# Attention of a diffusion trunk: scores of narrow maps in two alternating bank pairs and transposes split by bank, against one home for the scores, one place for the transposes and copies ahead of the exponentials

## The chip, the cores and the metric

The kernel runs on one core of one Trainium2 chip. The metric is the device time of one launch in microseconds (us), as the median of several runs. The engines of a core that are named below: PE (TensorE, matmuls and transposes), ACT (ScalarE), DVE (VectorE), POOL (GpSimd), SP (SyncE, which only issues DMAs here). PSUM is the accumulator memory that PE writes, ACT and DVE read: 8 banks of 512 float32 columns on 128 partitions.

## The reference, cut to what matters

Two layers (DEPTH = 2) run over 512 latent tokens and 128 context tokens, 640 in all, width 1024. Each layer projects to q, k and v, attends in three head groups, projects out, and then runs a mixture of 16,384 single-neuron experts (128 experts for each token), which gathers most of the bytes of the kernel.

```python
s_lat = einsum(q_row, k_blk) * scale + bias        # group A: 6 heads, a window of the grid, plus context keys
p = softmax(concatenate([s_lat, s_ctx]))
o = einsum(p_lat, v_blk) + einsum(p_ctx, v_ctx)
pd = softmax(s[:, :, 0]) - lam * softmax(s[:, :, 1])   # group B: 4 heads, two maps each
# group C: 6 query heads, 2 key heads, plain softmax over latent and context keys
```

## The kernel before

A **map** is the score matrix of one head for one block of 128 query tokens. There are NMAP = 100 maps in a layer: 30 of group A, then 40 of B, then 30 of C. Each is 128 rows by `width(m)` columns: in A 384, 512, 512, 384 and 128 for the token blocks t = 0 to 4, in B and C 640 for t = 0 to 3 and 128 for t = 4 (context tokens). An **item** is what is multiplied with v: one map in A and C, two mixed maps in B. A **unit** is two items, the two heads `hh` = 0 and 1 that share a 128-row output. Every engine walks over the NPAIR = 50 **pairs** of maps (2k, 2k+1), each in its own program order, and the engines meet through semaphores. In A and C a pair is a whole unit; in B it is one item, and two pairs make a unit.

In iteration k of `attention`:

- PE computes the scores of pair k (L610 to L617), multiplies the probabilities of pair k-2 with v into the columns `O_AT` of bank 5 where a unit ends there (L635), transposes the probabilities of pair k-1 in blocks of 128x128 (L653), and then runs one tile of the modulation matmul of later use (`mod_tile`, L531), 32 tiles in iterations 2 to 33.
- DVE adds the bias (A only, L1155), takes each map's row maximum (L1156), then the reciprocals of the row sums (L1161), and in B mixes the two maps (L1168).
- ACT does the exponential of each map with its row sum (L844, an ACTIVATE and a short ACTIVATION_READ_ACCUMULATOR), copies the finished output from bank 5 (L850, semaphore `o_evac`), and copies the transposed probabilities from PSUM to `probT` (L859, semaphore `pt_done`). After every eighth modulation tile it copies their sum (`mod_copy`, L786, 2 rows of 1024), and PE's first tile of the next eight waits for that.
- POOL scales the probabilities (L1415), in B only the second map of each item.
- SP loads weight blocks of 512 KB into a ring of four.

Before the change ACT's order in iteration k is: exponential of map 2k, output copy of pair k-2, exponential of map 2k+1, both copies of pair k-1, modulation copy.

The scores of map x of a pair lie at bank 2x. Where a pair is narrow (`narrow(k)`: at most 512 columns, so one bank) the homes alternate between bank 2x and 2x+1, and `score_free` then lets the scores of pair k start when the exponentials of pair k-2 are done. Otherwise they wait for those of pair k-1.

The transposes of head 0 lie in bank 4 and the first 128 columns of bank 5; those of head 1, when wide, in the last 128 columns of bank 5 and bank 6, rotated so that the last block lies in bank 5, and when narrow in bank 6 alone. `turn_order` puts all blocks outside bank 5 first, and only the first block inside it waits for `o_evac`.

Of the kernel before, what the change touches and what calls it, by code (L numbers as in the profile page):

```python
# [27 lines left out]
ACT = mybir.ActivationFunctionType  # L28
AX_X = mybir.AxisListType.X

P = 128
# [91 lines left out]
def width(m):  # L123
    return span(m)[1] + NCTX
# [3 lines left out]
NMAP, NITEM, NUNIT = len(MAPS), len(ITEMS), len(UNITS)  # L128
NPAIR = NMAP // 2
MOD_PAIR = 2  # L130
O_AT = 5 * 512 + 192
BY_LAST = {it["last"]: i for i, it in enumerate(ITEMS)}
UNIT_BY_LAST = {ITEMS[u["last"]]["last"]: i for i, u in enumerate(UNITS)}
# [3 lines left out]
    return [BY_LAST[n] for n in (2 * k, 2 * k + 1) if n in BY_LAST] if 0 <= k < NPAIR else []  # L137


def turn_wide(i):  # L140
    return width(ITEMS[i]) == TOK
# [18 lines left out]
def narrow(k):  # L160
    return width(MAPS[2 * k]) <= 512
# [12 lines left out]


def pair_unit(k):
    return UNIT_BY_LAST.get(2 * k + 1) if 0 <= k < NPAIR else None
# [47 lines left out]
def build(nc, a):  # L225
    with ExitStack() as ctx:
# [106 lines left out]
        def score(k, x):  # L333
            return flat[:, 512 * score_home(k, x):512 * score_home(k, x) + TOK]

        def con(name, p=P):
            return const[0:p, CO[name]:CO[name] + dict(CONSTS)[name]]
# [136 lines left out]
        def _(pe):  # L474
# [119 lines left out]
            def attention(l):  # L594
# [3 lines left out]
                for k in range(NPAIR + 2):  # L598
                    n = 2 * k
                    if k < NPAIR:  # L600
                        if score_free(k) is not None:
                            pe.wait_ge(exp_done, NMAP * l + 2 * score_free(k) + 2)
                        two = [(MAPS[n + x], score(k, x)) for x in range(2)]
                        last = [None, None]
                        for lat in range(2 if MAPS[n]["t"] < TT - 1 else 1):
                            for x, (m, ps) in enumerate(two):
                                kp, kn, t = m["kp"], m["kn"], m["t"]
                                q = qk[kp:kp + kn, m["q"], t * P:(t + 1) * P]
                                if t == TT - 1:
                                    last[x] = pe.matmul(ps[:, 0:NCTX], q, qk[kp:kp + kn, m["k"], NLAT:TOK],  # L610
                                                        start=True, stop=True)
                                elif lat == 0:
                                    at_, nk = span(m)
                                    pe.matmul(ps[:, 0:nk], q, qk[kp:kp + kn, m["k"], at_:at_ + nk], start=True, stop=True)  # L614
                                else:
                                    nk = span(m)[1]
                                    last[x] = pe.matmul(ps[:, nk:nk + NCTX], q, kc[kp:kp + kn, m["cc"], :], start=True,  # L617
                                                        stop=True)
                        for x in range(2):
                            last[x].then_inc(score_done, 1)  # L620
                    if k == 0:
                        spread_sum()
                    u = pair_unit(k - 2)
                    if u is not None:
                        it = ITEMS[UNITS[u]["last"]]
                        pe.wait_ge(pt_done, NITEM * l + UNITS[u]["last"] + 1)
                        if u >= 1:
                            pe.wait_ge(o_evac, NUNIT * l + u)
                        nb = width(it) // P
                        i0 = UNITS[u]["last"] - 1  # L630
                        for b in range(nb):
                            for hh in range(2):
                                vs = slice(it["vcol"] - 64 + 64 * hh, it["vcol"] + 64 * hh)
                                v = vc[:, vs] if nb > 1 and b == nb - 1 else vN[:, span(it)[0] // P + b, vs]
                                last = pe.matmul(flat[64 * hh:64 * hh + 64, O_AT:O_AT + P], v,  # L635
                                                 probT[:, u % 2, hh, turn_place(i0 + hh, b) * P:(turn_place(i0 + hh, b) + 1) * P],
                                                 start=(b == 0), stop=(b == nb - 1))
                        last.then_inc(pv_done, 1)
                    turned = pair_items(k - 1)
                    for i in turned:  # L640
                        it = ITEMS[i]
                        if it["kind"] == "B":
                            pe.wait_ge(mixed, NMIXED * l + MIXED[i] + 1)
                        else:
                            pe.wait_ge(scaled, NSCALED * l + SCALED[it["last"]] + 1)
                    if turned and turned[0] > 0:
                        pe.wait_ge(pt_done, NITEM * l + turned[0])
                    inner, outer = turn_order(turned)
                    for i, b in inner + outer:
# [5 lines left out]
                        if b == width(ITEMS[i]) // P - 1:  # L655
# [105 lines left out]
        def _(act):  # L761
# [72 lines left out]
            def attention(l):  # L834
                for k in range(NPAIR + 2):
                    u = pair_unit(k - 2)
                    for x in range(2):
                        if k < NPAIR:
                            n = 2 * k + x
                            w = width(MAPS[n])  # L840
                            act.wait_ge(max_done, NMAP * l + n + 1)
                            if n >= NPROB:
                                act.wait_ge(tr_done, NITEM * l + MAPS[n - NPROB]["item"] + 1)
                            act.activation(prob[:, n % NPROB, 0:w], score(k, x)[:, 0:w], ACT.Exp,  # L844
                                           bias=stat[:, 0, n % NPROB:n % NPROB + 1],
                                           accum_out=stat[:, 1, n % NPROB:n % NPROB + 1]).then_inc(exp_done, 1)
                        if x == 0 and u is not None:
                            act.wait_ge(pv_done, NUNIT * l + u + 1)
                            tok = slice(UNITS[u]["t"] * P, (UNITS[u]["t"] + 1) * P)
                            act.activation(oT[:, UNITS[u]["chunk"], tok], flat[:, O_AT:O_AT + P],  # L850
                                           ACT.Copy).then_inc(o_evac, 1)
                    turned = pair_items(k - 1)
                    for i in turned:
                        it = ITEMS[i]
                        w = width(it)
                        act.wait_ge(tr_done, NITEM * l + (turned[-1] if turn_wide(i) else i) + 1)
                        if it["unit"] >= 2:
                            act.wait_ge(pv_done, NUNIT * l + it["unit"] - 1)
                        act.activation(probT[:, it["unit"] % 2, it["hh"], 0:w], flat[:, turn_at(i):turn_at(i) + w],  # L859
                                       ACT.Copy).then_inc(pt_done, 1)  # L860
# [99 lines left out]
        def _(dve):  # L960
# [170 lines left out]
            def attention(l):  # L1131
# [14 lines left out]
                for k in range(NPAIR):  # L1146
                    for n in (2 * k, 2 * k + 1):
                        m = MAPS[n]
                        ps = score(k, n % 2)
# [396 lines left out]
```

## Time and profile before

| | |
|---|---|
| median of 3 runs | 4831.26 us (4826.46 to 4834.68) |
| the profiled execution | 4826.46 us |
| its span, first to last instruction | 4824.7 us |
| mean granted TensorE clock | 0.942 of full speed |
| PE, DVE, ACT, POOL busy | 75%, 58%, 29%, 29% of the span |
| attention, from the third pair's scores to the last output copy | 217.1 us in each layer |

The span holds two layers, each with a stretch of attention; the long stretches between are the gathered experts. Busy shares of the whole span say little of the stretch at hand, so windows and the order in time of the attention stretches are read. In a timeline row the columns are start (us), duration (us), engine, line and operation, operands, count of merged instructions, and in brackets the idle time before it with what ended it. PE's merged rows overlap the next by the pipeline's tail. PEclk is the granted clock, 1.00 for 2.4 GHz and 0.50 for 1.2 GHz.

### The profile page before, as it was taken

What the parts mean: (1) busy time and instruction counts of PE and PEld (TensorE: products, weight loads), DVE (VectorE), ACT (ScalarE), POOL (GpSimd) and SP (SyncE); (2) the same over time, 40 slices, a digit from 0 to 9 for tenths busy, and PEclk for the clock granted to TensorE, in tenths of its full rate; (3) what the DMA queues carried; (4) which work ended last, traced back from release to release, by engine and by line L of the source; (5) the groups of instructions that cost most, each with busy time, mean ns of one, the idle gap of its engine ahead of it and who ended that gap; (6) DMA issues with size and microseconds to landing.
All of it is one profiled execution on the core that took longest, in us unless ns stands there. A gap on an engine that the chain in (4) does not pass through costs nothing.

```text
span 4824.7 us, 42367 instructions
## 1 busy us (share of the span) xinstructions
PE 3626.3 (75%) x14116; PEld 1662.8 (34%) x14116; DVE 2813.4 (58%) x6028; ACT 1422.5 (29%) x4223; POOL 1380.4 (29%) x1475
## 2 busy tenths in 40 slices
PE   5788786777777777777768877957777777777776
PEld 2464453222322322232236443522222222222222
DVE  3544566756756756654454546577467576575544
ACT  2235332222222232222221452222222322222222
POOL 1012001333433333433310220033334334333332
PEclk7898998999999999999989898989999999999999
DMA  4122116999999999999921311179999999999996
GB/s 174 49 90 76 44 62 259 422 417 422 403 419 412 404 417 405 422 402 412 422 88 49 103 53 53 36 325 411 419 418 403 421 411 417 405 421 408 420 419 293
DMA packets 213531, 1460.20 MB, mean 303 GB/s; under 512 B 23936, under 2 KB 24192, under 8 KB 48448
## 3 DMA queue, kind: packets, MB, share of 16 engines
q0 software_dynamic: 185952, 1355.11, 68.0%
q1 hardware_dynamic: 27360, 102.39, 6.5%
q8 instruction: 111, 1.82, 0.2%
q14 instruction: 108, 0.88, 0.0%
HBM read 1453.21 MB, written 4.19 MB: 302 GB/s over the span
## 4 chain that ended last, share of the span: by engine, by line
DMA 38%; PE 37%; DVE 13%; ACT 6%; issue 4%; POOL 1%; SPq 0%; DVEq 0%; ACTq 0%; POOLq 0%
DMA hT<-expert_dram,work 19%; DMA work<-expert_dram,work 19%; PE psum L736 17%; PE psum L520 10%; DVE hT L1323 3%; DVE work L1323 3%; ACT work L939 2%; PE psum L586 2%; DVE work L1061 1%; PE psum L614 1%; ACT work L929 1%; PE psum L556 1%; DVE stat L1156 1%; PE psum L531 1%; PE psum L635 1%
## 5 line engine op out<-in xcount | busy, mean ns | idle before, releaser
L736 PE MATMUL psum<-work 128*128 128x512 f32 x3416 | 1606.2, 615 | 532.8 <-ACT work L939 532.5
L1323 DVE SCALAR_TENSOR_TENSOR work<-work,psum 128x1024 f32<-128x1024 f32 x854 | 1041.1, 1220 | 824.4 <-DMA work<-expert_dram,work 823.1
L1380 POOL DMA_INDIRECT work<-expert_dram,work x854 | 827.4, 969 | 1464.8 <-PE psum L736 1292.8
L736 PEld LDWEIGHTS psum<-work 128*128 128x128 f32 x3416 | 627.5, 193 | 1500.9 <-ACT work L939 861.7
L736 PE MATMUL psum<-hT,work 128*128 128x512 f32 x1704 | 814.2, 622 | 330.5 <-ACT work L939 330.3
L929 ACT ACTIVATE work<-work,xinv 128x2 f32<-128x2 f32 x640 | 189.1, 295 | 2352.5 <-DVE work L1323 1552.3
L1323 DVE SCALAR_TENSOR_TENSOR hT<-hT,psum 128x1024 f32<-128x1024 f32 x426 | 519.5, 1220 | 430.6 <-DMA hT<-expert_dram,work 430.3
L1380 POOL DMA_INDIRECT hT<-expert_dram,work x426 | 411.4, 966 | 848.6 <-PE psum L736 677.8
L736 PEld LDWEIGHTS psum<-hT,work 128*128 128x128 f32 x1704 | 316.0, 195 | 822.8 <-ACT work L939 500.6
L520 PE MATMUL psum<-hT,split 128*128 128x128 f16 (+1 forms) x2880 | 434.0, 312 | 51.8 <-DVE hT L1096 51.8
L939 ACT ACTIVATE work<-const,work 128x128 f32<-128x128 f32 x1280 | 433.9, 386 | 0.0
L520 PEld LDWEIGHTS psum<-hT,split 128*128 128x128 f16 x2880 | 232.8, 101 | 256.6 <-issue 69.1
L933 ACT ACTIVATE work<-work 128x1 f32<-128x1 f32 x1280 | 307.1, 287 | 20.8
L1010 DVE SCALAR_TENSOR_TENSOR split<-ring,bscale,split 128x1024 f16<-128x1024 f32 x88 | 112.8, 1282 | 200.6 <-ACT split L773 200.0
L844 ACT ACTIVATE work<-psum,stat 128x640 f32<-128x640 f32 (+3 forms) x200 | 133.7, 669 | 192.8 <-DVE stat L1156 191.6
L1156 DVE TENSOR_REDUCE stat<-psum 128x1 f32<-128x640 f32 (+3 forms) x200 | 126.7, 665 | 66.9 <-PE psum L617 58.2
L531 PE MATMUL psum<-ring,cT 128*2 128x512 f32 x384 | 113.2, 686 | 42.4 <-DMA ring<-w_mod_dram 25.6
L520 PE MATMUL psum<-work,split 128*128 128x512 f16 (+1 forms) x768 | 115.2, 311 | 26.1 <-DVE work L1181 26.1
L1404 POOL DMA_DIRECT2D out_kT<-work x6 | 4.1, 687 | 447.8 <-ACT work L823 447.8
L1415 POOL TENSOR_SCALAR work<-work,stat 128x640 f32<-128x640 f32 (+3 forms) x120 | 77.8, 648 | 168.1 <-DVE stat L1161 164.8
L773 ACT ACTIVATE split<-ring,bscale 128x1024 f16<-128x1024 f32 x88 | 100.3, 1140 | 82.2 <-DVE bscale L1001 82.1
L653 PE MATMUL psum<-const,work 128*128 128x128 f32 x600 | 99.2, 302 | 25.1 <-ACT hT L850 12.6
(152 smaller groups left out, 2689.2 us busy)
## 6 DMA issues: line engine op xcount, KB each, us to landing
ring<-w_mod_dram SPq DMA_DIRECT2D x96, 512.0 KB, 3.6
ring<-w_in_dram SPq DMA_DIRECT2D x40, 512.0 KB, 3.5
ring<-w_query_dram SPq DMA_DIRECT2D x32, 512.0 KB, 3.5
work<-expert_dram,work POOLq DMA_INDIRECT x854, 8.4
ring<-w_out_dram SPq DMA_DIRECT2D x16, 512.0 KB, 3.5
hT<-expert_dram,work POOLq DMA_INDIRECT x426, 8.4
work<-rpb_dram POOLq DMA_DIRECT2D x2, 2688.0 KB, 14.2
xT<-xT_dram SPq DMA_DIRECT2D x1, 2560.0 KB, 11.7
```

Source lines behind the costliest of these rows:

```text
L520: last = pe.matmul(out[:, lo:hi_], w[:, i, k, :], x[:, j, k, lo:hi_], start=(s == 0 and n == 0), stop=(s == KC - 1 and n == 2))
L531: last = pe.matmul(psum[32 * x:32 * x + 2, mod_home(l, c)[0], :], cT[:, k, :], ringx[:, n % RING, 512 * x:512 * x + 512], start=(k == 0), ...
L736: last = pe.matmul(out[:, cols_], diag[:, n % NDIAG, :], rows[n % NBUF][:, D + 512 * half:D + 512 * half + 512], start=(s == 0), stop=(s = ...
L773: act.activation(split[:, b % RING, 0], ring[:, n % RING], ACT.Copy, scale=bscale[:, b % RING:b % RING + 1]).then_inc(high_done, 1)
L844: act.activation(prob[:, n % NPROB, 0:w], score(k, x)[:, 0:w], ACT.Exp, bias=stat[:, 0, n % NPROB:n % NPROB + 1], accum_out=stat[:, 1, n % ...
L929: act.activation(act_out[:, s:s + 2], act_in[:, s:s + 2], ACT.Gelu_apprx_tanh, scale=xinv[:]).then_inc(gelu_done, 1)
L933: act.activation(coef[:, s + k:s + k + 1], act_out[:, s + k:s + k + 1], ACT.Copy, scale=weight[:, t % 2, s + k:s + k + 1]).then_inc(coef_d ...
L939: act.activation(diag[:, (n + k) % NDIAG, :], con("ident"), ACT.Copy, scale=coef[:, s + k:s + k + 1]).then_inc(diag_done, 1)
L1010: dve.scalar_tensor_tensor(sp_[:, 1, :], ring[:, (j + nb) % RING].rearrange("p c m -> p (c m)"), bscale[:, one(j)], sp_[:, 0, :], ALU.mult ...
L1156: dve.tensor_reduce(stat[:, 0, n % NPROB:n % NPROB + 1], ps[:, 0:width(m)], AX_X, ALU.max, negate=True).then_inc(max_done, 1)
L1323: dve.scalar_tensor_tensor(u, u, 1.0, pair[t % 2], ALU.mult, ALU.mult, accum_out=act_in[:, s:s + 1]).then_inc(dot_done, 1)
L1380: pool.indirect_dma_start(rows[n % NBUF], None, a[f"expert{l}"], bass.IndirectOffsetOnAxis(expert[:, t % 2, s:s + 1], 0)).then_inc(row_in[ ...
```

## The change

The two alternating homes go: every pair's scores lie in banks 0/1 and 2/3, and wait for both exponentials of the pair before. The transposes of head 1 always start in the last 128 columns of bank 5. PE waits for the output copy ahead of the first transpose of an iteration. Where a pair has two items, one block of head 1 (the one in bank 5) comes first, then all of head 0 (its bank 5 block first if there is one), then the rest of head 1. ACT's order in iteration k becomes: output copy of pair k-2, modulation copy, copy of the first item of pair k-1, exponential of map 2k, copy of the second item, exponential of map 2k+1. The number and shapes of the instructions stay.

```diff
+T_AT = (4 * 512, 5 * 512 + 384)
 O_AT = 5 * 512 + 192
-def turn_at(i):
-    return 4 * 512 if ITEMS[i]["hh"] == 0 else 5 * 512 + 384 if turn_wide(i) else 6 * 512
-def turn_place(i, b):
-    return (b + 1) % TT if ITEMS[i]["hh"] and turn_wide(i) else b
+def turn_blocks(i):
+    n = width(ITEMS[i]) // P
+    order = list(range(n))
+    return order[TT - 1:] + order[:TT - 1] if ITEMS[i]["hh"] == 0 else order
 def turn_order(items):
-    inner = [(i, b) for i in items for b in range(min(width(ITEMS[i]) // P, TT - 1))]
-    return inner, [(i, TT - 1) for i in items if turn_wide(i)]
-def score_home(k, x):
-    return 2 * x + (k % 2 if narrow(k) else 0)
-def score_free(k):
-    if k == 0 or (k == 1 and narrow(0) and narrow(1)):
-        return None
-    return k - 2 if narrow(k) and narrow(k - 1) else k - 1
+    if len(items) == 2:
+        i, j = items
+        if len(turn_blocks(j)) > 1:
+            return [(j, 0)] + [(i, b) for b in turn_blocks(i)] + [(j, b) for b in turn_blocks(j)[1:]]
+    return [(i, b) for i in items for b in turn_blocks(i)]
...
                     if k < NPAIR:
-                        if score_free(k) is not None:
-                            pe.wait_ge(exp_done, NMAP * l + 2 * score_free(k) + 2)
-                        two = [(MAPS[n + x], score(k, x)) for x in range(2)]
+                        if k > 0:
+                            pe.wait_ge(exp_done, NMAP * l + n)
+                        two = [(MAPS[n + x], pair[x]) for x in range(2)]
...
-                    inner, outer = turn_order(turned)
-                    for i, b in inner + outer:
-                        if (i, b) in outer[:1] and u is not None:
-                            pe.wait_ge(o_evac, NUNIT * l + u + 1)
-                        at_ = turn_at(i) + turn_place(i, b) * P
+                    if turned and u is not None:
+                        pe.wait_ge(o_evac, NUNIT * l + u + 1)
+                    for i, b in turn_order(turned):
+                        at_ = T_AT[ITEMS[i]["hh"]] + b * P
...
             def attention(l):
                 for k in range(NPAIR + 2):
                     u = pair_unit(k - 2)
+                    if u is not None:
+                        act.wait_ge(pv_done, NUNIT * l + u + 1)
+                        tok = slice(UNITS[u]["t"] * P, (UNITS[u]["t"] + 1) * P)
+                        act.activation(oT[:, UNITS[u]["chunk"], tok], flat[:, O_AT:O_AT + P],
+                                       ACT.Copy).then_inc(o_evac, 1)
+                    j = k - 1 - MOD_PAIR
+                    if 0 <= j < MOD_LATE and j % KC == KC - 1:
+                        mod_copy(l, FIRST_CHUNK + j // KC)
+                    turned = pair_items(k - 1)
                     for x in range(2):
+                        if x < len(turned):
+                            i = turned[x]
+                            ...
+                            act.wait_ge(tr_done, NITEM * l + i + 1)
+                            ...
+                            act.activation(probT[:, it["unit"] % 2, it["hh"], 0:w], flat[:, T_AT[it["hh"]]:T_AT[it["hh"]] + w],
+                                           ACT.Copy).then_inc(pt_done, 1)
                         if k < NPAIR:
...
-                            act.activation(prob[:, n % NPROB, 0:w], score(k, x)[:, 0:w], ACT.Exp,
+                            act.activation(prob[:, n % NPROB, 0:w], pair[x][:, 0:w], ACT.Exp,
...
-                        if x == 0 and u is not None:
-                            act.wait_ge(pv_done, NUNIT * l + u + 1)
-                            ...
-                    turned = pair_items(k - 1)
-                    for i in turned:
-                        ...
-                        act.wait_ge(tr_done, NITEM * l + (turned[-1] if turn_wide(i) else i) + 1)
-                        ...
-                    j = k - 1 - MOD_PAIR
-                    if 0 <= j < MOD_LATE and j % KC == KC - 1:
-                        mod_copy(l, FIRST_CHUNK + j // KC)
```

## Rows read from the trace of the kernel before

**Rows 1.** The page: the span, and the granted clock in 40 slices

```profile
span 4824.7 us, 42367 instructions
...
PEclk7898998999999999999989898989999999999999
```

**Rows 2.** Windows of attention: A, B, C of the first layer, then each layer whole

```profile
core 0: us, PE busy (x) PEld busy (x) DVE busy (x) ACT busy (x) POOL busy (x), PEclk, DMA share, GB/s
295.10:348.91 53.81, 48.70 (x392) 28.39 (x391) 26.56 (x75) 32.29 (x97) 16.37 (x28) 0.94 0.36 118
348.91:447.17 98.26, 80.62 (x487) 38.72 (x485) 47.46 (x99) 44.35 (x117) 15.31 (x19) 0.83 0.35 105
447.17:512.17 65.00, 52.78 (x491) 37.52 (x491) 26.66 (x63) 42.28 (x110) 21.79 (x31) 0.97 0.02 6
...
295.10:512.17 217.07, 182.10 (x1367) 104.63 (x1366) 100.68 (x236) 118.92 (x322) 53.47 (x78) 0.90 0.25 78
2667.26:2884.40 217.14, 182.18 (x1367) 104.67 (x1366) 100.67 (x236) 118.98 (x322) 53.47 (x78) 0.90 0.25 78
```

**Rows 3.** Timeline of one wide pair of group C

```profile
459.54 0.21 ACT L844 ACTIVATION_READ_ACCUMULATOR work<-psum,stat 128x1 f32 x1
459.64 1.30 ACT L859 ACTIVATE work<-psum 128x640 f32<-128x640 f32 x2
...
459.80 1.13 PE L614 MATMUL psum<-work 64*128 64x512 f32 x4 [0.20 <-ACT work L844]
...
461.08 1.31 PE L635 MATMUL psum<-work 128*64 128x128 f32 x20
...
462.04 0.79 ACT L844 ACTIVATE work<-psum,stat 128x640 f32<-128x640 f32 x1 [1.10 <-DVE stat L1156]
...
462.32 1.31 PE L653 MATMUL psum<-const,work 128*128 128x128 f32 x10
...
463.65 0.21 ACT L844 ACTIVATION_READ_ACCUMULATOR work<-psum,stat 128x1 f32 x1
```

**Rows 4.** Timeline of two wide pairs of group B

```profile
424.66 0.76 PE L653 MATMUL psum<-const,work 128*128 128x128 f32 x5 [0.30 <-DVE work L1168]
...
426.83 0.20 ACT L844 ACTIVATION_READ_ACCUMULATOR work<-psum,stat 128x1 f32 x1
...
428.24 0.88 DVE L1168 SCALAR_TENSOR_TENSOR work<-work,stat 128x640 f32<-128x640 f32 x1 [1.01 <-POOL work L1415]
...
430.68 0.27 ACT L850 ACTIVATE hT<-psum 128x128 f32<-128x128 f32 x1
...
431.51 0.21 ACT L844 ACTIVATION_READ_ACCUMULATOR work<-psum,stat 128x1 f32 x1
```

**Rows 5.** Timeline of group A: scores of 512 columns, exponential and copies

```profile
337.20 0.92 PE L614 MATMUL psum<-work 64*128 64x384 f32 x4
...
337.77 0.86 ACT L859 ACTIVATE work<-psum 128x384 f32<-128x384 f32 x2
...
337.95 0.39 PE L617 MATMUL psum<-work 64*128 64x128 f32 x4
...
339.69 0.69 ACT L844 ACTIVATE work<-psum,stat 128x512 f32<-128x512 f32 x1 [1.06 <-DVE stat L1156]
...
341.57 1.07 ACT L859 ACTIVATE work<-psum 128x512 f32<-128x512 f32 x2
```

**Rows 6.** Timeline where PE had stood idle, or ran at the lower clock

```profile
331.50 1.03 PE L531 MATMUL psum<-ring,cT 128*2 128x512 f32 x4 [3.04 <-ACT work L786]
332.46 1.65 PE L614 MATMUL psum<-work 64*128 64x384 f32 x4
...
359.14 2.08 PE L614 MATMUL psum<-work 32*128 32x512 f32 x4
...
361.58 1.33 PE L653 MATMUL psum<-const,work 128*128 128x128 f32 x5
...
367.07 2.40 PE L635 MATMUL psum<-work 128*64 128x128 f32 x20
...
404.57 1.13 PE L614 MATMUL psum<-work 32*128 32x512 f32 x4 [1.39 <-ACT work L844]
...
408.48 0.48 PE L653 MATMUL psum<-const,work 128*128 128x128 f32 x1 [1.16 <-ACT hT L850]
...
451.12 1.36 PE L614 MATMUL psum<-work 64*128 64x512 f32 x4 [2.34 <-ACT work L844]
```

More of the change, by code:

```diff
@@ L137, in pair_items, with turn_last @@
     return [BY_LAST[n] for n in (2 * k, 2 * k + 1) if n in BY_LAST] if 0 <= k < NPAIR else []
-def turn_wide(i):
-    return width(ITEMS[i]) == TOK
-def turn_at(i):
-    return 4 * 512 if ITEMS[i]["hh"] == 0 else 5 * 512 + 384 if turn_wide(i) else 6 * 512
-def turn_place(i, b):
-    return (b + 1) % TT if ITEMS[i]["hh"] and turn_wide(i) else b
-def turn_order(items):
-    inner = [(i, b) for i in items for b in range(min(width(ITEMS[i]) // P, TT - 1))]
-    return inner, [(i, TT - 1) for i in items if turn_wide(i)]
-def narrow(k):
-    return width(MAPS[2 * k]) <= 512
-def score_home(k, x):
-    return 2 * x + (k % 2 if narrow(k) else 0)
-def score_free(k):
-    if k == 0 or (k == 1 and narrow(0) and narrow(1)):
-        return None
-    return k - 2 if narrow(k) and narrow(k - 1) else k - 1
+def turn_blocks(i):
+    n = width(ITEMS[i]) // P
+    order = list(range(n))
+    return order[TT - 1:] + order[:TT - 1] if ITEMS[i]["hh"] == 0 else order
+def turn_last(i):
+    return turn_blocks(i)[-1]
+def turn_order(items):
+    if len(items) == 2:
[3 more added lines that the diff above has]
+    return [(i, b) for i in items for b in turn_blocks(i)]
 def pair_unit(k):
@@ L331, in mrow @@
             return work[32 * x:32 * x + 2, at_:at_ + 512]
-        def score(k, x):
-            return flat[:, 512 * score_home(k, x):512 * score_home(k, x) + TOK]
         def con(name, p=P):
@@ L629, in attention @@
                         nb = width(it) // P
-                        i0 = UNITS[u]["last"] - 1
                         for b in range(nb):
@@ L635, in attention @@
                                 last = pe.matmul(flat[64 * hh:64 * hh + 64, O_AT:O_AT + P], v,
-                                                 probT[:, u % 2, hh, turn_place(i0 + hh, b) * P:(turn_place(i0 + hh, b) + 1) * P],
+                                                 probT[:, u % 2, hh, b * P:(b + 1) * P],
                                                  start=(b == 0), stop=(b == nb - 1))
@@ L647, in attention @@
                         pe.wait_ge(pt_done, NITEM * l + turned[0])
[L648 to L652 removed]
+                    if turned and u is not None:
+                        pe.wait_ge(o_evac, NUNIT * l + u + 1)
+                    for i, b in turn_order(turned):
+                        at_ = T_AT[ITEMS[i]["hh"]] + b * P
                         last = pe.transpose(flat[:, at_:at_ + P],
                                             prob[:, ITEMS[i]["first"] % NPROB, b * P:(b + 1) * P], con("ident"))
[L655 removed]
+                        if b == turn_last(i):
                             last.then_inc(tr_done, 1)
@@ L836, in attention @@
                     u = pair_unit(k - 2)
-                    for x in range(2):
+                    if u is not None:
[7 more added lines that the diff above has]
+                    turned = pair_items(k - 1)
+                    for x in range(2):
+                        if x < len(turned):
+                            i = turned[x]
+                            it = ITEMS[i]
+                            w = width(it)
+                            act.wait_ge(tr_done, NITEM * l + i + 1)
+                            if it["unit"] >= 2:
+                                act.wait_ge(pv_done, NUNIT * l + it["unit"] - 1)
+                            act.activation(probT[:, it["unit"] % 2, it["hh"], 0:w], flat[:, T_AT[it["hh"]]:T_AT[it["hh"]] + w],
+                                           ACT.Copy).then_inc(pt_done, 1)
                         if k < NPAIR:
@@ L843, in attention @@
                                 act.wait_ge(tr_done, NITEM * l + MAPS[n - NPROB]["item"] + 1)
-                            act.activation(prob[:, n % NPROB, 0:w], score(k, x)[:, 0:w], ACT.Exp,
+                            act.activation(prob[:, n % NPROB, 0:w], pair[x][:, 0:w], ACT.Exp,
                                            bias=stat[:, 0, n % NPROB:n % NPROB + 1],
                                            accum_out=stat[:, 1, n % NPROB:n % NPROB + 1]).then_inc(exp_done, 1)
-                        if x == 0 and u is not None:
-                            act.wait_ge(pv_done, NUNIT * l + u + 1)
-                            tok = slice(UNITS[u]["t"] * P, (UNITS[u]["t"] + 1) * P)
-                            act.activation(oT[:, UNITS[u]["chunk"], tok], flat[:, O_AT:O_AT + P],
-                                           ACT.Copy).then_inc(o_evac, 1)
-                    turned = pair_items(k - 1)
-                    for i in turned:
-                        it = ITEMS[i]
-                        w = width(it)
-                        act.wait_ge(tr_done, NITEM * l + (turned[-1] if turn_wide(i) else i) + 1)
[L857 to L860, printed above, removed]
-                    j = k - 1 - MOD_PAIR
-                    if 0 <= j < MOD_LATE and j % KC == KC - 1:
-                        mod_copy(l, FIRST_CHUNK + j // KC)
                 act.wait_ge(o_evac, NUNIT * (l + 1))
@@ L1148, in attention @@
                         m = MAPS[n]
-                        ps = score(k, n % 2)
+                        ps = pair[n % 2]
                         lat = m["t"] < TT - 1
```

## The prediction, before the changed kernel was run

> **What bounds the kernel now.** I read the page first. Its span and its clock line [rows 1] say that the whole is 4824.7 us and that PE has mostly the full clock. The change touches attention alone, so I cut attention into windows [rows 2]: from the third pair's scores to the last output copy it takes 217.07 us in the first layer and 217.14 us in the second, 9% of the span together. Nothing of other stages runs beside it except 32 modulation tiles, and the next stage needs its last output, so a microsecond lost in it is a microsecond of the kernel. Of the first layer's 217 us, group A takes 53.8 (13 pairs), B 98.3 (20 pairs), C 65.0 (15 pairs and the tail).
>
> Then I read the order in time, to see which loop closes each pair. In C [rows 3] the exponential of the pair's second map ends at 459.54 + 0.21 = 459.75, the scores start 0.05 later, the first exponential at 462.04, and the next second exponential ends at 463.86: 4.11 us, all of it scores, row maximum, two exponentials. The product with v, the transposes and the copies lie beside it. In B [rows 4] the loop is 427.03 to 431.72, 4.69 us where a unit ends, and some 4.5 where none does: POOL's scaling, DVE's mix (ends at 429.12, 2.09 after the loop's start), row maximum, two exponentials. Again no transpose and no copy is in it. In A the double homes let the scores run a pair ahead, and PE itself is the bound (48.7 busy of 53.8 us [rows 2]).
>
> **The change part by part.** The instructions stay the same; only waits and order change. So all costs are in what ends last. I measure every pair from the end of the last exponential of the pair before (0) to its own.
>
> Pieces, all at the full clock. Scores of a wide pair hold PE for 461.08 - 459.80 = 1.28; product with v of 20 matmuls 1.31, transposes of 10 blocks 1.31 [rows 3]; 5 blocks 0.76, so a block is 0.11 and the pipeline's tail 0.22; output copy 0.27 [rows 4]. A hand-over between engines is 0.05 (459.75 to 459.80). On ACT a wide exponential holds the engine 0.78 and the last ends 0.11 later with its row sum; a copy of 640 columns holds it 0.60 (two take 1.30, a tail of 0.10 once). In A, scores hold PE 1.07, an exponential of 512 columns ACT 0.68, a copy 0.50 at 512 columns and 0.40 at 384 [rows 5].
>
> *Group C, wide pair with a wide one before and two before.* Now both exponentials of pair k wait behind the first copy of pair k-1 on ACT's in-order queue. That copy waits for the transposes, they wait for the output copy (`o_evac`), and that waits for the product, which follows the scores on PE. Step by step: scores 0.05 to 1.32; product done 2.63, seen 2.68; output copy to 2.95; transposes start 3.00; six blocks (one of head 1, five of head 0) are seen done at 3.00 + 0.22 + 6 x 0.11 + 0.05 = 3.93; then copy 0.60, exponential 0.78, copy 0.60, exponential 0.89: 6.8. Before: 4.11. Queued behind the waiting copy are both exponentials, and for them wait DVE's reciprocals, POOL's scaling and PE's next scores. The five kinds of pair of a C chunk come to 5.5, 5.9, 6.8, 6.8 and 5.1, 30.1 where before a chunk takes some 20.1. With the first pair after B at 4.0 and a tail of 3.4 (product, output copy, narrow transposes, copies, product, output copy) C takes 92.0 after the change, against 65.0: **+27.0**.
>
> *Group B.* Transposes wait for the mix at 2.09 anyway. Without a unit: start 2.15, seen done 2.97, copy 0.60 ahead of the first exponential, two exponentials 1.67: 5.2. With a unit: transposes start at 3.00, seen done 3.82, then the same 2.27: 6.1. The copy of 0.60 was behind the exponentials before and cost nothing; that cover is gone. Narrow pairs come to 4.4, 3.5 and, with a narrow one before, 4.0 and 5.2. A chunk of ten is 51.1, two are 102.2, the first pair after A adds 1.1, the modulation copies 0.15 three times, as each (1.17 us) runs beside the transposes and ends 0.1 to 0.2 after them: 103.7 against 98.3: **+5.4**. It is this little because B before holds stalls that go. Before, PE waits for the modulation copy behind exponentials and copies, with the next scores queued behind it: 3.04 us idle at 331.50 [rows 6], and the like twice in B. In the new order the copy lies right after the output copy.
>
> *Group A.* The lost double home puts the scores back behind the exponentials, and the copies put the rest on the loop too. For token blocks 0 to 4: 4.2, 4.9, 5.7, 5.4, 4.2, as for block 2: scores to 1.12, product of 12 to 2.05, output copy to 2.37, five transpose blocks seen done 3.19, copy 0.50, exponential 0.68, copy 0.50, last exponential 0.78. A chunk is 24.4. From the third pair on: 15.3 for the rest of the first chunk, 2.2 more for PE still at the lower clock there, 48.7 for two chunks: 66.2 against 53.8. The second pair can no longer be computed ahead: 3.1 more. **+15.5**.
>
> Sum of these: 47.9 a layer, 95.8 in all, if PE keeps the full clock.
>
> *The clock.* At the lower clock, 1.2 GHz, the same scores take PE 2.43 (359.14 to the end of what follows), the product 2.40 and five blocks 1.33 [rows 6]. All three would now be on the loop of C: 1.16 + 1.09 + 0.70 more for a wide pair, 9.7 instead of 6.8. What makes it fall: after 2.34 and 3.04 us of idle PE the scores run at 1.36 and 1.65 where 1.13 and 0.92 are usual; after a single gap of 1.39 they still take 1.13, but after several gaps in a row (1.39, then 1.16 at 408.48) one transpose takes 0.48 for 0.33 [rows 6]. Group B has this already, at a mean clock of 0.83, C hardly, at 0.97 [rows 2]. In the new order a C pair leaves PE idle from the last transpose (4.3) to the next scores (6.8): 2.5 us in four pairs of five. B leaves 1.3 after each modulation tile and up to 0.9 before the transposes. So I expect the clock to fall in most pairs of C, and to come back during the product: 1.16 for the scores and 0.2 of the product, in 12 pairs, 16 a layer. All of B at the lower clock would add 32.7 a layer (0.9 without a unit, 2.8 with one); I take half, as it was 34% low before and has more gaps now: 16. A keeps PE busy about 70% and I take nothing (bounds 0 and 30). **+32 a layer, +65 in all**; bounds 0 and 140 for B and C.
>
> The Trainium skill (TensorE: Matmul & The Clock Gate, "A second HAM failure mode: psum-queue depth-cycling") says that a PE which idles briefly between matmul groups while it cycles through PSUM makes the clock oscillate, and the rows at 451.12 and 408.48 agree. By it B and C would swing as I take it; without it the sum stops at +96.
>
> Other edits cost nothing: the order of blocks and the place of head 1 move no instruction's size, and SP's ring of weight blocks gets more time for each tile than before. POOL and DVE have slack (22 and 27 of 65 us in C).
>
> Sum: 4826.46 (the profiled execution; the median is 0.1% above it) + 95.8 + 65 = 4987; against the median 4992. I say 4989, 3.3% slower.
>
> **The rivals.**
> (1) PE keeps the full clock throughout: 4826.5 + 96 = 4922. For it: C before held 1.00 through gaps of about 1 us; against it, the rows after 2.34 and 3.04.
> (2) B and C stay low nearly all the time: 4826.5 + 96 + 140 = 5062. Against it: the work after 451.12 brought the clock back within one pair.
> (3) Transposes finish before the first exponential is due, and only the single home in A counts: 2 x 15.5 = 31: 4857. Against it: the exponential is due at 2.3 in C, and the transposes start at 3.0 behind the output copy.
> (4) Faster. The three stalls of each layer on the modulation copy go, with the low clock that follows them. B before is 98.3 where its warm pairs add to 86.8 (16 of 4.6, 4 of 3.3), so 11.5 go there and 2.9 in A: 29 in all, 4798. It decides if the first transposes of a pair are done 0.60 before the exponential is due, at 1.7 after the loop's start; my sum has them at 2.97 to 3.93.
> (5) No change: double homes are worth nothing and gain and loss cancel, 4826 to 4836. The Trainium skill (same page, "HAM oscillation — how this bites in real kernels") reports a matmul kernel to which PSUM double-buffering "gave no further gain"; there the second buffer would not be the loop, while here row 337.20's scores start before the exponentials of the pair before have ended.
>
> **How the numbers follow.** My forecast 0.62, (1) 0.17, (2) 0.10, (3) 0.05, (4) 0.03, (5) 0.03. Anything within 0.2% (10 us) a measurement of this kernel hardly tells from no change. Slower 0.94, same 0.03, faster 0.03. The range goes from a little under (1) to (2): 4905 to 5065, which leaves out (3) to (5) and the edges.
>
> **What would show it.** Right: C's wide pairs at 6.8 us or more from scores to scores, the first copy L859 directly ahead of the first exponential, and each waiting for PE L653; transposes waiting for L850; ACT's waits for DVE L1156 nearly gone; A some 66, B 104 to 120, C 92 to 110 us; PEclk of C under 0.9; no wait of PE for L786. Wrong: the first exponential waiting for the row maximum still, or C at 0.97 of the clock (then (1)). The least certain step is how often the clock falls.

## The result, and the profile after

The changed kernel takes 5008.02 us (median of 6 runs, 5000.28 to 5022.82) against 4832.76 us for the kernel before (6 runs): a ratio of 1.0362, 95% interval 1.034 to 1.0383. It is 175 us slower; 158 had been forecast (4989 against 4831, the median known then).

The profiled execution of the changed kernel took 4980.59 us, less than any of its timed runs, with a span of 4978.8, 154 more than before [rows 1]. Windows of the same stretches as [rows 2] come first, A, B and C of the first layer, then each layer's attention whole:

```profile
296.20:362.71 66.51, 48.26 (x391) 27.46 (x391) 27.30 (x73) 30.84 (x93) 15.39 (x26) 0.97 0.32 96
362.71:480.30 117.59, 85.64 (x486) 41.99 (x486) 47.19 (x100) 46.50 (x118) 15.77 (x20) 0.80 0.28 90
480.30:596.00 115.70, 76.68 (x491) 53.63 (x491) 26.67 (x63) 42.21 (x107) 21.90 (x31) 0.69 0.00 1
...
296.20:596.26 300.06, 210.58 (x1366) 123.09 (x1366) 101.15 (x234) 119.81 (x318) 53.06 (x77) 0.80 0.18 57
2746.93:3047.00 300.07, 213.78 (x1366) 121.73 (x1366) 101.51 (x234) 119.83 (x318) 53.08 (x77) 0.78 0.18 57
```

ACT, DVE and POOL do the same work in the same time as in [rows 2] (119.8 us of ACT against 118.9), and yet the stretch is 83.0 us longer: 300.06 against 217.07. To that come 3.1 us ahead of it, where the second pair's scores now wait. Two layers make 172, which is the timed difference within 3 us. The span's 154 is less because this one execution was 18 us shorter elsewhere: the stretch between the two attentions took 2135.5 us against 2142.9 and the one behind them 1931.8 against 1940.3, the gathered experts, which the change does not touch.

The order in time shows the new loop. A pair of group A with full clock (block 3, after block 2):

```profile
327.92 0.70 PE L596 MATMUL psum<-work 64*128 64x256 f32 x4 [1.23 <-ACT work L842]
...
329.92 0.28 ACT L820 ACTIVATE hT<-psum 128x128 f32<-128x128 f32 x1 [2.05 <-PE psum L616]
...
330.34 1.06 PE L633 MATMUL psum<-const,work 128*128 128x128 f32 x8 [0.47 <-ACT hT L820]
331.11 0.60 ACT L834 ACTIVATE work<-psum 128x512 f32<-128x512 f32 x1 [0.92 <-PE psum L633]
...
331.61 0.57 ACT L842 ACTIVATE work<-psum,stat 128x384 f32<-128x384 f32 x1
...
333.37 0.49 PE L592 MATMUL psum<-work 64*128 64x128 f32 x4 [1.01 <-ACT work L842]
```

Scores (L596), product, output copy (L820), transposes (L633), copy (L834), exponential (L842), copy, exponential, next scores: 333.37 - 327.92 = 5.45 us, and every step waits for the one before (left out between the rows: the product, the second copy and the second exponential). The exponential has no idle time in front of it; what waited for DVE's maximum in [rows 3] now waits in the copy for PE. A wide pair of C, with the clock down, against [rows 3]:

```profile
502.17 2.08 PE L596 MATMUL psum<-work 64*128 64x512 f32 x4 [2.50 <-ACT work L842]
...
504.60 2.40 PE L616 MATMUL psum<-work 128*64 128x128 f32 x20
...
507.05 0.28 ACT L820 ACTIVATE hT<-psum 128x128 f32<-128x128 f32 x1 [4.93 <-PE psum L616]
...
507.47 2.37 PE L633 MATMUL psum<-const,work 128*128 128x128 f32 x10 [0.47 <-ACT hT L820]
509.01 0.70 ACT L834 ACTIVATE work<-psum 128x640 f32<-128x640 f32 x1 [1.69 <-PE psum L633]
...
511.92 0.58 PE L592 MATMUL psum<-work 64*128 64x128 f32 x2 [2.09 <-ACT work L842]
```

9.75 us from scores to scores, where 4.11 was usual, and the matmuls take what they take at 1.2 GHz: 2.40 for the product of 20 instead of 1.31. For such a pair, all of it at the lower clock, the prediction's sum had 9.7.

The waits of the first layer's attention, after and then before (who waited for whom, us in total, times, longest):

```profile
ACT hT L820 <- PE psum L616: 113.3, 40, 4.9
...
ACT work L834 <- PE psum L633: 66.4, 45, 3.5
```

```profile
ACT work L844 <- DVE stat L1156: 87.3, 50, 5.3
```

ACT waited for DVE's maximum before, 87.3 us in all; now it waits for PE: for the product and for the transposes in a pair of A or C, for the transposes alone in a pair of B that ends no unit.

### The profile page after: what moved, and what is told of

It reads as the page before. It is cut to its first block, busy times and chain, and to the rows that moved or that the text cites. A ratio compares the mean times of both kernels' runs of the same rounds, so it can differ in the third digit from the quotient of the medians.

```text
span 4978.8 us, 42425 instructions
## 1 busy us (share of the span) xinstructions
PE 3670.4 (74%) x14116; PEld 1690.3 (34%) x14116; DVE 2815.9 (57%) x6028; ACT 1427.4 (29%) x4223; POOL 1387.5 (28%) x1475
## 4 chain that ended last, share of the span: by engine, by line
PE 39%; DMA 36%; DVE 12%; ACT 8%; issue 4%; POOL 0%; SPq 0%; ACTq 0%; DVEq 0%; POOLq 0%
DMA work<-expert_dram,work 26%; PE psum L716 17%; PE psum L502 10%; DMA hT<-expert_dram,work 10%; DVE work L1304 4%; ACT work L842 3%; PE psum L616 2%; PE psum L596 2%; PE psum L633 2%; ACT work L920 2%; PE psum L568 2%; DVE hT L1304 1%; DVE work L1042 1%; ACT work L910 1%; PE psum L538 1%
## 5 line engine op out<-in xcount | busy, mean ns | idle before, releaser
L716 PE MATMUL psum<-hT,work 128*128 128x512 f32 x1704 | 795.4, 610 | 306.5 <-ACT work L920 302.7
L991 DVE SCALAR_TENSOR_TENSOR split<-ring,bscale,split 128x1024 f16<-128x1024 f32 x88 | 112.8, 1282 | 199.6 <-ACT split L753 199.0
L596 PE MATMUL psum<-work 32*128 32x512 f32 (+3 forms) x320 | 111.0, 779 | 106.7 <-ACT work L842 104.8
L1142 DVE RECIPROCAL stat<-stat 128x1 f32<-128x1 f32 x200 | 32.8, 164 | 275.4 <-ACT work L842 275.4
L633 PE MATMUL psum<-const,work 128*128 128x128 f32 x600 | 105.4, 323 | 49.9 <-ACT hT L820 35.6
L842 ACT ACTIVATE work<-psum,stat 128x640 f32<-128x640 f32 (+3 forms) x200 | 133.5, 671 | 15.1 <-DVE stat L1137 15.1
```

What stands on the lines that cost most here:

```text
L633: last = pe.transpose(flat[:, at_:at_ + P], prob[:, ITEMS[i]["first"] % NPROB, b * P:(b + 1) * P], con("ident"))
L716: last = pe.matmul(out[:, cols_], diag[:, n % NDIAG, :], rows[n % NBUF][:, D + 512 * half:D + 512 * half + 512], start=(s == 0), stop=(s = ...
L842: act.activation(prob[:, n % NPROB, 0:w], pair[x][:, 0:w], ACT.Exp, bias=stat[:, 0, n % NPROB:n % NPROB + 1], accum_out=stat[:, 1, n % NPR ...
```

## The experiments

The first layer's stretches, from the same points as [rows 2], with "start" for the first scores to the third pair's and C up to the start of the last output copy:

| kernel | start | A | B | C | median us | ratio, 95% interval |
|---|---|---|---|---|---|---|
| before | 12.1 | 53.8 | 98.3 | 64.8 | 4832 | 1 |
| after | 15.2 | 66.5 | 117.6 | 115.7 | 5008 | 1.0362 (1.034 to 1.0383) |
| single_home | 15.2 | 57.4 | 98.3 | 64.7 | 4850 | 1.0034 (1.0015 to 1.0052) |
| act_order_only | 12.1 | 51.4 | 111.2 | 105.5 | 4938 | 1.0208 (1.0187 to 1.0229) |
| copies_last | 15.2 | 56.7 | 89.6 | 73.0 | 4847 | 1.0025 (1.0004 to 1.0045) |
| filler_in_c | 15.2 | 66.5 | 120.9 | 95.1 | 4969 | 1.0288 (1.0263 to 1.0312) |
| mod_copy_early | 12.1 | 49.8 | 94.9 | 64.7 | 4812 | 0.9971 (0.9952 to 0.9991) |
| mod_copy_late | 15.2 | 69.7 | 124.1 | 112.8 | 5015 | 1.039 (1.0352 to 1.0427) |
| evac_between | 15.2 | 65.8 | 90.9 | 71.4 | 4865 | 1.0062 (1.0037 to 1.0086) |

The stretches come from one profiled execution each; the medians are of 4 to 12 runs, and each ratio is against runs of before taken beside them (medians 4829 to 4833). A repeats within a kernel to 0.1 us between the layers, but B and C need not where the clock moves: 94.9 and 91.4 for B of mod_copy_early, 112.8 and 109.5 for C of mod_copy_late. A difference of 3 us in one B or C is no effect by itself.

**The single home alone.** On the kernel before:

```diff
-    return 2 * x + (k % 2 if narrow(k) else 0)
+    return 2 * x
...
-    return k - 2 if narrow(k) and narrow(k - 1) else k - 1
+    return None if k == 0 else k - 1
```

> The kernel before, with the alternating homes of narrow scores alone taken away: scores of map x always at bank 2x, and always behind the exponentials of the pair before. Theory (the loop scores, row maximum, two exponentials closes again in A, but transposes and copies stay beside it): a block-2 pair of A takes 4.5 us (scores seen at 1.2, bias and maximum 1.3, 1.2 more for the second map, its exponential 0.8), against 4.3 now; the second pair costs 2 us at the start of each layer; A +4 to +8 us a layer, B and C unchanged, in all +8 to +16 us (4839 to 4849). Rival (the double home is most of what the change lost): +31 us or more. Rival (double homes are worth nothing): 0.

4849.7 us, +0.34%. A +3.6 and the start +3.1 us a layer, B and C the same to 0.1 us: 13.3 us from the trace, 17.4 by the medians, just above the 8 to 16 that were expected; the start cost 3.1, not 2. The double home is worth something, so the rival that gives it nothing falls, but it is a tenth of the loss, not the rival's 31 us.

**ScalarE's order alone.** The kernel before with the changed ACT program, its own homes and its own place for the transposes:

```diff
+                    if u is not None:
+                        ... output copy
+                    ... modulation copy
                     for x in range(2):
+                        if x < len(turned):
+                            ... copy of item x of pair k-1
                         if k < NPAIR:
                             ... exponential
-                        if x == 0 and u is not None:
-                            ... output copy
-                    for i in turned:
-                        ... copy
-                    ... modulation copy
```

> The kernel before with only ScalarE's order changed: output copy, modulation copy, copy of item 0, exponential, copy of item 1, exponential. Homes of the scores and places and order of the transposes stay. Theory (copies ahead of the exponentials put the transposes on the loop wherever scores are wide): a wide pair of C takes 6.8 us from scores to scores at the full clock instead of 4.11, and more where the clock falls; B without a unit 5.2, with one 5.7; A stays within 3 us of before, since its scores run a pair ahead. In all +90 to +130 us (4920 to 4960), PEclk of C below 0.8. Rival (the order on ScalarE is free, what costs is the single home and the output copy ahead of all transposes): under +30 us.

4937.7 us, +2.1%: 105 of the 175 us. A gets shorter (51.4 for 53.8), C goes from 64.8 to 105.5. PEclk of C came to 0.82, just above the bound that had been given (below 0.8). The scores of three pairs of C, one after the other (only the rows ahead of which PE stood idle are shown):

```profile
511.81 1.13 PE L614 MATMUL psum<-work 64*128 64x512 f32 x4 [2.94 <-ACT work L862]
...
518.58 0.49 PE L610 MATMUL psum<-work 64*128 64x128 f32 x4 [2.94 <-ACT work L862]
...
523.64 1.95 PE L614 MATMUL psum<-work 64*128 64x512 f32 x4 [2.08 <-ACT work L862]
```

A wide pair with the full clock takes 518.58 - 511.81 = 6.77 us where 6.8 had been worked out. The clock held through two idle times of 2.94 us and fell at the next one, of 2.08 (0.49 is what narrow scores take at the full clock, 1.95 is wide scores mostly at the lower one).

**The two copies back behind the exponentials.** On the changed kernel:

```diff
                     for x in range(2):
-                        if x < len(turned):
-                            ... copy of item x
                         if k < NPAIR:
                             ... exponential
+                    for i in turned:
+                        ... copy
```

> The kernel after with the two copies of transposed probabilities put back behind both exponentials; output copy and modulation copy stay at the head of the iteration, and PE's order, waits and homes stay as after. Theory (the copies ahead are the cost): the exponential now waits only for the output copy, seen at 2.84 us after the loop's start against 2.29 for the row maximum, so a wide pair of C takes 4.7 us, B with a unit 5.1 and without one 4.5, A 4.6 to 5; the clock stays up in C. In all +20 to +50 us against before (4850 to 4880), so the copies' place is worth more than 120 us of the change. Rival (PE's wait for the output copy ahead of the first transpose is what costs): C stays above 6 us a pair, over +100 us.

4846.5 us, a little under the expected range (4850 to 4880) and 161 less than the changed kernel (each against its own runs of before: 1.0362 against 1.0025). The one move takes nearly all of the loss away, though PE still waits for the output copy ahead of every first transpose. The rival that blamed that wait would have left C above 6 us a pair; C is 73.0 in all. B at 89.6 is even 8.7 under before, at PEclk 0.94 for 0.83. The modulation copy's early place alone gives B 3.4 (mod_copy_early, below) and the single home nothing (98.3); where the rest comes from was not isolated, but it stays when the output copy goes back to its old place (evac_between, 90.9).

**Work put into PE's idle time.** On the changed kernel, in group C only, behind the transposes; nothing reads the result:

```diff
+                    if 36 <= k < NPAIR:
+                        pe.wait_ge(mod_row, NCHUNK * (l + 1))
+                        for _ in range(2):
+                            pe.matmul(psum[:, 7, :], con("ones"), xT[:, 0, 0:512], start=True, stop=True)
```

> The kernel after with two more matmuls of 128x512 in each iteration from 36 to 49, behind the transposes, into bank 7, which nothing reads afterwards: work added in PE's idle time of group C only (about 1.8 us of 2.5). Theory (C is 24 us a layer above its 92 because the clock falls in PE's gaps): PEclk of C comes to 0.95 or more, a wide pair to 6.8 to 7.0 us, C to 92 to 96 us a layer from 115.7, the whole about 40 us less than the changed kernel: 4960 to 4975. Rival (the rest of C is waits, not the clock, or the fall doesn't come from idle time): no gain, or longer by the added 1.8 us a pair, 5008 to 5060.

4968.6 us: some 40 us less than the changed kernel, with 56 matmuls more. Two pairs of C in PE's order of time (L643 is the added work):

```profile
528.45 1.13 PE L596 MATMUL psum<-work 64*128 64x512 f32 x4 [0.78 <-ACT work L846]
529.42 0.39 PE L599 MATMUL psum<-work 64*128 64x128 f32 x4
529.73 1.31 PE L616 MATMUL psum<-work 128*64 128x128 f32 x20
531.51 1.28 PE L633 MATMUL psum<-const,work 128*128 128x128 f32 x10 [0.47 <-ACT hT L824]
532.63 1.88 PE L643 MATMUL psum<-xT,const 128*128 128x512 f32 x4
535.30 1.13 PE L596 MATMUL psum<-work 64*128 64x512 f32 x4 [0.78 <-ACT work L846]
```

The gap ahead of the scores is 0.78 instead of 2.50 us, the matmuls run at the full clock, and the pair takes 6.85 us, as worked out for the full clock. The window of C has PEclk 0.95 for 0.69:

```profile
485.50:580.90 95.40, 78.41 (x547) 47.67 (x547) 26.68 (x63) 42.45 (x107) 21.83 (x31) 0.95 0.00 1
```

C takes 95.1 us in the first layer and 96.5 in the second, just above the 92 to 96 expected. So of the 51 us that C lost in a layer, some 20 are the clock (20.5 and 19.0), shown by giving the clock back with the order left alone, and some 30 are the loop. B, which the edit does not touch, took 3.3 us more in this execution (PEclk 0.75 for 0.80).

**The modulation copy, both ways.** On the kernel before, moved to the start of ACT's iteration; and on the changed kernel, moved back to the end:

```diff
                     u = pair_unit(k - 2)
+                    j = k - 1 - MOD_PAIR
+                    if 0 <= j < MOD_LATE and j % KC == KC - 1:
+                        mod_copy(l, FIRST_CHUNK + j // KC)
                     for x in range(2):
...
-                    j = k - 1 - MOD_PAIR
-                    if 0 <= j < MOD_LATE and j % KC == KC - 1:
-                        mod_copy(l, FIRST_CHUNK + j // KC)
```

> The kernel before with only the modulation copy moved: from the end of ScalarE's iteration k (behind exponentials and copies) to its start. Homes, transposes and the order of exponentials and copies stay as before. Theory (the change hid a gain: PE stands behind that copy three times a layer, with the next scores queued behind it, and the clock falls after it): PE no longer waits for the copy; A 51.4 instead of 53.8 us, B 87 instead of 98.3, C unchanged; 13 to 14 us a layer, 26 to 28 in all: 4804 to 4807. Rival (the waits are filled by other stalls, or the clock falls in B anyway): less than 8 us gained. It would be the fastest of all versions.

> The changed kernel with only the modulation copy moved back to the end of ScalarE's iteration. Theory (the early copy is a gain inside the change that hides part of its loss): three stalls of PE a layer come back, each 2 to 3 us on the loop since scores now wait for PE behind the stalled tile, A +2, B +5 to +9 us a layer, some of it the clock: 5022 to 5035. Rival (in the changed order the place of this copy is free): 5008 within 5 us.

Early, on the kernel before: 4812.5 us, 0.29% less (0.09 to 0.48), the fastest version here. That is 16 us where the theory had 26 to 28 and the rival under 8: both missed. A is 4.1 shorter, more than expected, B only 3.4 in the first layer and 6.9 in the second instead of 11: the clock still falls there. PEclk of B is 0.84, which was 0.83 [rows 2]:

```profile
292.63:342.38 49.75, 47.13 (x392) 27.43 (x391) 26.49 (x75) 32.43 (x97) 16.37 (x28) 0.97 0.41 128
342.38:437.23 94.85, 80.19 (x488) 38.55 (x486) 47.59 (x99) 45.86 (x118) 15.31 (x19) 0.84 0.35 109
```

Where it falls can be read in PE's order of time:

```profile
350.40 0.47 PE L653 MATMUL psum<-const,work 128*128 128x128 f32 x1 [1.16 <-ACT hT L853]
350.81 1.87 PE L531 MATMUL psum<-ring,cT 128*2 128x512 f32 x4
...
385.03 1.33 PE L653 MATMUL psum<-const,work 128*128 128x128 f32 x5 [1.16 <-DVE work L1168]
...
398.80 0.47 PE L653 MATMUL psum<-const,work 128*128 128x128 f32 x1 [1.16 <-ACT hT L853]
```

The two long falls of the first layer, from 350.40 and from 398.80, some 13 us each, begin where PE waits 1.16 us for the output copy (L853), which this edit leaves in its place. A short one, at 385.03, begins at a narrow pair of context tokens, where PE waits for the mix; at the narrow pairs of the second layer the same wait of 1.16 us brought none. On the kernel before, too, the clock falls at 408.48 [rows 6], behind the wait for the output copy, and PE's wait for the modulation copy comes after that. So the low clock in B does not begin with that copy, and moving it could not bring all of the clock back.

Late, on the changed kernel: 5015.1 us, which the medians do not tell from 5008 (the intervals 1.0352 to 1.0427 and 1.034 to 1.0383 overlap). The attention stretches are 6.8 us a layer longer, just under what was expected, and the total is under it too: A +3.2 in both layers, B +6.5 and +9.7, C 2.9 and 6.1 less, though no modulation copy is in C. Both edits show a gain inside the change, 7 to 9 us a layer; the part in A, 4.1 and 3.2 us, is the same in both layers, the part in B is not.

**The output copy between the exponentials as well.** On copies_last:

```diff
-                    if u is not None:
-                        ... output copy
                     for x in range(2):
                         ... exponential
+                        if x == 0 and u is not None:
+                            ... output copy
```

> The version with both copies last (4846.5 us), with the output copy too put back between the two exponentials; the modulation copy stays at the head. What is left of the change is the single home, the place of head 1's transposes, and PE's wait for the output copy ahead of the first transpose. Theory (that wait costs only what the transposes' end is later than the exponentials' end): output copy ends 3.35 after the loop's start in C, transposes 3.4 to 4.7, the next scores at 4.7: C 4.75 a wide pair, 71 to 73 us, as with the output copy ahead (4.65, 72.5 measured); B 88 to 92, A 56 to 57; the whole within 10 us of 4846. Rival (PE's wait is free once ScalarE's order is back): C 65 us and the whole 4828 or less.

4865.5 us, 19 above copies_last where at most 10 was expected. B and C came as expected (90.9 and 71.4), A did not: 65.8 for the expected 56 to 57. The trace shows it in PE's and ACT's rows of one pair:

```profile
319.94 0.69 ACT L828 ACTIVATE work<-psum,stat 128x512 f32<-128x512 f32 x1 [2.84 <-DVE stat L1136]
...
320.62 0.27 ACT L834 ACTIVATE hT<-psum 128x128 f32<-128x128 f32 x1
...
321.03 0.84 PE L633 MATMUL psum<-const,work 128*128 128x128 f32 x6 [2.08 <-ACT hT L834]
...
321.81 1.62 PE L513 MATMUL psum<-ring,cT 128*2 128x512 f32 x4
...
323.35 1.65 PE L596 MATMUL psum<-work 64*128 64x384 f32 x4
```

PE stands idle for 2.08 us until the output copy, then has transposes and a modulation tile before the next scores; the exponentials had ended at 321.92. The modulation tile, which the expectation left out, puts PE on the loop of A, and the clock falls behind the idle time on top: the tile takes 1.62 us for 1.03. So PE's wait is not free in A: it depends on where ACT puts the output copy.

## Why the prediction came out as it did, step by step

- **Everything lies in attention.** Right: 172 of 175 us.
- **The start, +3.1 us a layer.** Measured 15.2 for 12.1.
- **Group A, 66.2.** Measured 66.5 in both layers. A chunk of five pairs takes 24.45 us (scores at 313.20 to scores at 337.65) where 24.4 was worked out from rows of before. PEclk 0.97.
- **Group B, 103.7 plus 16 for the clock.** 117.6 and 117.7. Pairs at the full clock take 464.64 - 459.43 = 5.21 us without a unit and 470.79 - 464.64 = 6.15 with one, for 5.2 and 6.1 forecast. The 16 was half of the cost of B wholly at the lower clock, and the half was a choice, not worked out; PEclk was 0.80 and, in the second layer, 0.77, the lower clock in 40 and 46% of B, so it came out near by luck as much as by reason. The waits on the modulation copy went nearly as foreseen (one of 0.66 us and two of 0.33 are left in the first layer, where three of 0.15 were forecast).
- **Group C, +27 by the loop.** With the clock held up C takes 95.1 and 96.5 us, with 92.0 forecast, part of the difference being pairs ahead of the first added matmul and PEclk still at 0.95. The wide pair is 6.85 us for 6.8.
- **The clock, the mis-sized term.** The prediction let the clock "come back during the product: 1.16 for the scores and 0.2 of the product, in 12 pairs, 16 a layer." The number of pairs was right: in the first layer the scores of 11 of the 15 pairs of C ran wholly or mostly at the lower clock. The coming back was wrong. In 8 of them the product ran at the lower clock to its end, 2.35 to 2.40 us for 1.31, and in four iterations the transposes did too, 2.37 for 1.31: at 502.17 scores, product and all ten transposes, and the next pairs, at 511.92 and 519.11, began low again. PEclk of C was 0.69, so the lower clock held 62% of it. The term came to 24 us (115.7 less 92.0) instead of 16, and C to 115.7, above the 92 to 110 that the prediction had given as its sign. With B 2 us less than forecast, the sum was 5.6 us a layer short: 86.1 measured, 80.4 forecast. That is 11 of the 17 us by which 175 is above 158; 3 more lie outside the two stretches, and 3 in the 4989 that was said for a sum of 4992.
- **The rival that PE keeps its clock** is excluded by PEclk 0.80 and 0.69, **low nearly all the time** by the pairs at 558.75 and 564.19 with 1.13 us scores. **The double home alone** was priced at 31 us and measured 17; both it and **faster** failed at the same place: the first copy starts 3.2 us after A's scores (327.92 to 331.11), far behind the maximum. The gain that the rival "faster" named exists and is smaller than its 29 us: 16 us (4828.96 to 4812.48). That rival put B's low clock down to the stalls on the modulation copy; in B it begins ahead of them, behind PE's wait for the output copy (408.48 [rows 6]).

The scores of the pairs named above, group B first, then C:

```profile
459.43 1.13 PE L596 MATMUL psum<-work 32*128 32x512 f32 x4 [1.39 <-ACT work L842]
...
464.64 1.13 PE L596 MATMUL psum<-work 32*128 32x512 f32 x4 [1.39 <-ACT work L842]
...
470.79 0.49 PE L592 MATMUL psum<-work 32*128 32x128 f32 x4 [1.39 <-ACT work L842]
...
519.11 2.08 PE L596 MATMUL psum<-work 64*128 64x512 f32 x4 [1.23 <-ACT work L842]
...
558.75 1.13 PE L596 MATMUL psum<-work 64*128 64x512 f32 x4 [1.65 <-ACT work L842]
...
564.19 1.13 PE L596 MATMUL psum<-work 64*128 64x512 f32 x4 [1.98 <-ACT work L842]
```

The Trainium skill (TensorE: Matmul & The Clock Gate, "A second HAM failure mode: psum-queue depth-cycling") says that short idle times between matmul groups make the clock oscillate and cost throughput; C at 0.69, and 0.95 once the idle time is filled, agree. Its line that PSUM double-buffering "gave no further gain" ("HAM oscillation — how this bites in real kernels") holds for its kernel; here taking the second buffer away costs 0.34% (single_home).

What stays open: the parts do not simply add. ScalarE's order alone is 105 us, the single home alone 17, together with the place of head 1 and PE's wait 175. The rest, some 50, lies by the stretches at 11.5 us a layer in A, 6.3 in B and 10.3 in C. In C it is mostly more low clock (115.7 us at 0.69 against 105.5 at 0.82). In A, it is argued but not shown, the copies ahead put the pairs on the long loop once the scores no longer run ahead (66.5 against 51.4). The wait ahead of the first transpose was not tried with the double home and the new ACT order together, since it came with the head 1 place.

## What to carry to other kernels

On an engine that works in order, what stands ahead of an instruction is part of its dependencies: a copy that nobody hurries for, put ahead of the exponential that everyone waits for, pulled the product, the output copy and the transposes into the loop, though no instruction was added. Work out the loop in both orders from rows of the trace before moving anything; here that gave A within 1% and C, with the clock held up, within 5%. Then look at the idle time that the longer loop leaves PE, for the clock makes the loss larger than the loop says, and look for the gain mixed in with it: the modulation copy's early place, taken by itself, was worth 0.3%.

## What the runs showed of the hardware

More work made the kernel faster: 28 extra matmuls of 128x512 a layer in PE's idle time shortened it by 40 us. The gap ahead of the scores went from 2.50 to 0.78 us and PEclk of C from 0.69 to 0.95 (0.93 in the second layer). But the length of one gap does not decide: with ScalarE's order alone the clock held through gaps of 2.94 us (511.81, 518.58) and fell at one of 2.08 (523.64), and in B it fell at gaps of 1.16 us (350.40) and not at others of the same length. How soon the clock comes back was not steady either: at 451.12 before [rows 6] it was back within one pair, after the change scores, products and transposes stayed at the lower clock from 502.17 to 524.41. And an execution's time outside the changed stretch moved by 18 us from one profile to the next, more than several of the effects studied here; the stretches of A repeated between the layers to 0.1 us, those of B and C differed by up to 3.5 us.
